# Hybrid decoder layer on eight cores: activations in one transfer ahead of the first weights, 19 dummy products for 8

### What is the reference?

```python
def layer(x, ...):
    h = rmsnorm(x, g_mix)
    z = h @ w_in                                   # 1024 x (512 + 512 + 128 + 128 + 2048)
    u, q, k, v, gl = jnp.split(z, SPLITS, axis=-1)
    a = pool_mix(u, pool_prefix, pos0, w_pool_grp, pool_scale)
    o, k_state, v_state = attend(q, k, v, sinks)
    ga, gb = jnp.split(jax.nn.sigmoid(gl), N_BRANCHES, axis=-1)
    mixed = ga * (a @ w_branch_pool) + gb * (o @ w_branch_attn)
    x = x + mixed @ w_out
    f, conv_state = conv_ffn(x, conv_prefix, g_ffn, w_up, conv_w, conv_b, w_down)
    x = x + f
    ...
# then y = rmsnorm(x, g_final)
```

### What was edited?

SyncE issues all of xT in one transfer, then pair 0 in two halves, then the whole pairs as before; the semaphores and the waits on them follow. TensorE runs 19 dummy products instead of 8. No product, layout or buffer of the layer is changed.

```diff
--- before.py
+++ after.py
@@ -75,7 +75,7 @@
 AUX = 3
 SCORES = 4
 
-WARM = 8
+WARM = 19
 
 Y_PARTS = [slice(0, 3), slice(3, 6), slice(6, KD)]
 
@@ -190,8 +190,8 @@
             return ctx.enter_context(nc.semaphore(name))
 
 
-        x_in = [sem(f"x_in{n}") for n in range(4)]
-        w_first = [sem(f"w_first{n}") for n in range(4)]
+        x_in = sem("x_in")
+        w_first = [sem(f"w_first{n}") for n in range(2)]
         w_in = [sem(f"w_in{n}") for n in range(RING)]
         vec_in, ident_in, table_in = sem("vec_in"), sem("ident_in"), sem("table_in")
         cache_in, pool_in, conv_in = sem("cache_in"), sem("pool_in"), sem("conv_in")
@@ -258,9 +258,9 @@
         def _(sp):
 
             first = weights[0].rearrange("p (t c) -> p t c", c=P)
-            for n in range(4):
-                sp.dma_start(xT[:, 2 * n:2 * n + 2, :], x[:, 2 * n:2 * n + 2, :]).then_inc(x_in[n], 16)
-                sp.dma_start(ring[:, 0, 4 * n:4 * n + 4, :], first[:, 4 * n:4 * n + 4, :]).then_inc(w_first[n], 16)
+            sp.dma_start(xT[:, :, :], x).then_inc(x_in, 16)
+            for n in range(2):
+                sp.dma_start(ring[:, 0, 8 * n:8 * n + 8, :], first[:, 8 * n:8 * n + 8, :]).then_inc(w_first[n], 16)
             for i in range(1, PAIRS):
                 if i >= RING:
 
@@ -291,8 +291,8 @@
 
                 pair, n = divmod(tile_no, 16)
                 if pair == 0:
-                    if n % 4 == 0:
-                        pe.wait_ge(w_first[n // 4], 16)
+                    if n % 8 == 0:
+                        pe.wait_ge(w_first[n // 8], 16)
                 elif n == 0:
                     pe.wait_ge(w_in[pair % RING], landed(2 * pair))
                 return ring[:, pair % RING, n, :]
@@ -486,7 +486,8 @@
             a.dma_start(vec[:, :], vectors).then_inc(vec_in, 16)
             for n in range(4):
                 rows = slice(2 * n, 2 * n + 2)
-                a.wait_ge(x_in[n], 16)
+                if n == 0:
+                    a.wait_ge(x_in, 16)
                 a.activation(sqx[:, rows, :], xT[:, rows, :], ACT.Square).then_inc(x_sq, 1)
 
             def rough_inverse_root(n, cols):
@@ -578,8 +579,8 @@
             dve.memset(eps[:, :], EPS).then_inc(ones_done, 1)
             dve.wait_ge(vec_in, 16)
             for k in range(KD):
-                if k % 2 == 0:
-                    dve.wait_ge(x_in[k // 2], 16)
+                if k == 0:
+                    dve.wait_ge(x_in, 16)
                 dve.tensor_scalar(xg[:, k, :], xT[:, k, :], vec[:, V_GMIX + k:V_GMIX + k + 1], None, ALU.mult)\
                     .then_inc(xg_done, 1)
                 if k >= 3 and k % 2:
```

### What does the profiler show before the change?

The page is one execution under the profiler, slowest core; times in us unless marked ns, Lnnn a source line. Parts: engine busy times, 40 slices in busy tenths (PEclk is TensorE's granted clock), DMA queues, the critical chain, the costliest instruction groups (busy, mean ns, idle before and its releaser), DMA issues.

```text
span 239.6 us, 4367 instructions; the slowest of 8 cores (237.0 to 239.6 us)
## 1 busy us (share of the span) xinstructions
PE 225.5 (94%) x1818; PEld 219.4 (92%) x1818; DVE 86.6 (36%) x274; ACT 56.0 (23%) x136; POOL 30.7 (13%) x73
## 2 busy tenths in 40 slices
PE   6769999999999999999999999999999999999960
PEld 5649999999799999999999999999999999999950
DVE  1424259615020432112645546455464611010021
ACT  3242006510011001242623324233242431010010
POOL 0004301970000002440000000000000202112100
PEclk9799999999999999999999999999999999999995
DMA  6999999999999999999999999999999940000002
GB/s 137 222 318 307 316 318 240 313 311 349 309 319 321 336 324 334 342 328 339 336 334 339 327 339 328 321 297 291 289 275 278 268 167 0 3 0 3 0 0 94
DMA packets 10675, 60.34 MB, mean 252 GB/s; under 512 B 1504, under 2 KB 2416, under 8 KB 3872
## 3 DMA queue, kind: packets, MB, share of 16 engines
q1 hardware_dynamic: 10080, 58.91, 78.4%
q0 software_dynamic: 288, 0.84, 1.3%
q10 hardware_dynamic: 288, 0.32, 0.4%
HBM read 58.66 MB, written 1.40 MB: 251 GB/s over the span
## 4 chain that ended last, share of the span: by engine, by line
PE 85%; DMA 5%; DVE 4%; ACT 3%; SPq 1%; issue 0%; DVEq 0%
PE PS L319 63%; PE PS L474 17%; DMA xT<-x 5%; ACT prob L512 2%; PE PS L370 1%; PE PS L424 1%; PE PS L397 1%; SPq L263 1%; ACT L518 1%; SPq L262 1%; DVE big L639 0%; DVE prob L632 0%; DVE yg L754 0%; PE PS L409 0%; PE PS L339 0%
## 5 line engine op out<-in xcount | busy, mean ns | idle before, releaser
L319 PE MATMUL PS<-h2g,ring 128*128 128x138 f32 x704 | 83.4, 280 | 0.0
L319 PEld LDWEIGHTS PS<-h2g,ring 128*128 128x128 f32 x704 | 83.2, 189 | 0.0
L474 PE MATMUL PS<-act,ring 128*128 128x138 f32 x352 | 41.7, 280 | 0.0
L474 PEld LDWEIGHTS PS<-act,ring 128*128 128x128 f32 x352 | 41.6, 190 | 0.0
L535 ACT ACTIVATE conv<-ext,vec 128x138 f32<-128x138 f32 x44 | 19.7, 494 | 52.1 <-DVE ext L717 52.1
L319 PEld LDWEIGHTS PS<-hn,ring 128*128 128x128 f32 x256 | 30.6, 189 | 1.3 <-issue 0.8
L319 PE MATMUL PS<-hn,ring 128*128 128x138 f32 x256 | 31.5, 281 | 0.2 <-ACT gates L518 0.2
L729 DVE SCALAR_TENSOR_TENSOR conv<-ext,vec,conv 128x138 f32<-128x138 f32 x88 | 27.7, 357 | 0.8
L716 DVE TENSOR_TENSOR ext<-PS,inv 128x138 f32<-128x138 f32 x22 | 6.6, 302 | 33.4 <-PE PS L319 33.3
L319 PE MATMUL PS<-xg,ring 128*128 128x138 f32 (+1 forms) x128 | 17.0, 289 | 0.1
L319 PEld LDWEIGHTS PS<-xg,ring 128*128 128x128 f32 x128 | 16.1, 189 | 1.0 <-issue 0.6
(11 more groups left out here) (133 smaller groups left out, 166.8 us busy)
## 6 DMA issues: line engine op xcount, KB each, us to landing
ring<-weights SPq DMA_DIRECT2D x53, 1024.0 KB, 18.4
xT<-x SPq DMA_DIRECT2D x4, 266.0 KB, 7.1
ring<-weights SPq DMA_DIRECT2D x4, 256.0 KB, 8.2
u<-uext POOLq DMA_DIRECT2D x1, 336.0 KB, 8.0
table<-tables SPq DMA_DIRECT2D x1, 297.0 KB, 13.8
wgrp<-pool_w SPq DMA_DIRECT2D x1, 256.0 KB, 17.0
y<-yg SPq DMA_DIRECT2D x1, 207.0 KB, 2.5
y<-yg ACTq DMA_DIRECT2D x1, 207.0 KB, 4.0
```

Of the source, the lines that this page charges most:

```text
L319: ins = pe.matmul(out, w, row(n), start=n == 0, stop=n == count - 1)
L474: ins = pe.matmul(acc(f"down{m}")[:, 0:OWN], w, act[:, k, :], start=k == 0, stop=k == NFF - 1)
```

### How long did it take before?

| | |
|---|---|
| time, median of 3 runs | 240.82 us (240.73 to 241.43) |
| time of the profiled execution | 241.39 us |
| its span, slowest core (core 2) | 239.6 us |
| spans of the 8 cores | 237.0 to 239.6 us |
| PE busy in the span | 225.5 us (94%) |
| PEclk in 40 slices | `9799999999999999999999999999999999999995` |
| DMA busy in 40 slices | `6999999999999999999999999999999940000002` |
| chain, by engine | PE 85%; DMA 5%; DVE 4%; ACT 3% |

### Did it help?

New time over old: 1.0104, so slower.

| | before | after |
|---|---|---|
| time, median | 240.95 us (240.73 to 241.43) | 243.60 us (243.36 to 243.92, three runs) |
| ratio | | 1.0104 (1.0074 to 1.0134) |
| profiled execution, its slowest span | 241.39, 239.6 us | 243.36, 240.9 us |
| first key product, by core | 6.64 to 9.04 us | 9.66 to 12.88 us |
| first query product, by core | 17.81 to 19.37 us | 17.36 to 23.26 us |

The change is slower by 1.0%. A fourth run of the changed kernel took 266.9 us, with two cores at a mean granted clock of 0.88 where the others had 0.98 or more, and is left out of the comparison; with it the median would be 243.76 us.

What follows compares the result with a forecast made beforehand. TensorE's chain to 230 us was taken as the bound, its query start set by the last activations' landing. Queries 2.9 us earlier, less perhaps 0.5 us, were put at 2.2 us: 240.8 to 238.6 us, range 236.8 to 241.0 us.

Steps and rivals of the forecast that it cites:

- An earlier start of the queries moves the end by about as much: First query product, 19.16 us on the slowest core: starting it earlier moves the end about equally, as TensorE hardly stops until 230 us.
- Larger rows bring the rate of the later pairs: First transfers: 250 to 300 GB/s from 2.2 us, activations at about 6.5 us, weight halves at 8.5 and 10.5 us.
- the forecast's query start: First query product on the slowest core: forecast at about 16.3 us, 2.9 us earlier than the 19.16 us before.
- the same sum: First half's landing to queries: 8.5 us, then 7.2 us of key and value products and 0.45 us for squares; about 16.3 us.
- a shared 0.5 us: Before the queries: perhaps 0.5 us of the gain lost to the dummies or the second weight pair, due by 16 us.
- Nineteen dummies end at 7.0 to 9.4 us: TensorE before the first key product: dummies end about when the first weight half lands and hold the clock up.
- The second pair of weights might hold the queries back: Query start: the second pair must land by 16 us; it or the dummies might take perhaps 0.5 us of the gain.
- The other side: First transfers at 190 GB/s: half at 10.3 us, lower clock 2.5 us, queries 20.5 us, time 242.1 us; slower chance 0.13.
- A chance of 0.13 for a loss: Whole kernel: the forecast's chance that the change is slower by over 0.3%, 0.13.

### Why was the prediction wrong: the first half of the weights landed 1 to 4 us late, and TensorE's clock fell?

The forecast was a gain of 2.2 us; the change lost about 2.6 us (243.60 against 240.95 us, ratio 1.0104, 1.0074 to 1.0134).

**The main cause.** The first key product must now wait for all activations and for half of the first pair of weights, 1.6 MB, where it used to wait for a quarter of each, 0.5 MB. On the core that started its queries last (core 3 before, core 5 after) this data was complete at 12.6 us, against 8.9 us, and the first product started at 12.73 us instead of 9.04 us. Seventeen products, 7.65 us at full pace, run from the first product to the queries. Before, they could begin with the first quarters and go on while later pieces landed: on core 2, the slowest by span, twelve of them had started by 14.12 us, before the last quarter of the activations was there at 14.70 us. Now none can start before half of the weights has landed. The latest query start was 23.26 us instead of 19.37 us: 3.69 us from the later first product, 0.2 us from the pace. The lower clock makes both kernels slow: after idling, the granted clock was 0.50 (1.2 instead of 2.4 GHz) on both of these cores, and it took 10.3 us before and 10.5 us after from the first product to the queries, where 7.65 us is the full pace. The added dummies were to save this and didn't, as the first product came 5.4 us after their end.

**What shows it.** With the new transfers alone, the dummies left at 8, the loss was there (243.45 us beside 241.61 us). With the 19 dummies alone it wasn't (241.42 us, ratio 0.9998). With 40 dummies on the changed kernel, which kept TensorE busy until the weights landed, every product ran at 0.45 us, the latest query start was 20.42 us, and the time was 242.18 us, 1.0023 times before (0.9999 to 1.0047). So the kernel with the late landing comes back near the time of before only by being spared a lower clock that the last core before still has; the lower clock costs 2.8 us of query start in the changed kernel and 1.3 to 1.9 us of time. With the first pair of weights in quarters again, behind the one transfer of the activations, the time was 242.55 us (1.0047): three cores started at 8.6 to 9.2 us, the slowest at 12.90 us, as with the halves. So the halves make about half of the loss; that the one transfer of the activations ahead makes the rest is argued, as no run split the activations again and kept the halves. With the weights first and the activations behind them it was 244.28 us (1.0163): the first product then waited for 2.1 MB.

Point by point:

- *An earlier start of the queries moves the end by about as much.* The direction holds: from the first query product to the issue of the last-but-one store of the output these two cores took 214.8 us, before and after. The size doesn't. In the two profiled executions the latest query start moved 3.89 us, the end of that core only 1.5 us (239.4 to 240.9 us), because the last two stores of the output landed in 4.0 and 4.5 us before and 2.3 and 2.1 us after. Before, the cores finished within 2.6 us of each other; after, they were spread over 5.8 us. Outside the longest span 0.7 us came on top (243.36 less 240.9 us, against 241.39 less 239.6 us), which no row explains.
- *Larger rows bring the rate of the later pairs: the activations at 6.5 us, the first half at 8.5 us, the second at 10.5 us.* **This step failed.** For the activations the rate came about right, 285 GB/s at 4 to 6 us, though their last parts landed at 7.7 to 9.7 us. For the weights it didn't: as they followed, the rate fell to 146 GB/s over 3 us on the slowest core, and the first half landed at 9.5 to 12.7 us. Low rates with small rows had been read as an effect of the rows' size; the same low rate came back with rows of 4 KB. In all, the transfers did get better: the whole first pair had landed by 11.2 to 14.0 us, against 13.7 to 15.6 us before. But the forecast's query start hangs on one landing, the first half's, with all seventeen products behind it. With 12.6 us for 8.5 us the same sum gives 20.3 us, 0.9 us behind the 19.37 us of before even at the full clock. The lower clock added 2.9 us, which the sum had at nothing, beyond a shared 0.5 us for its dummies and the second pair. Two slips are small: 8.5 us and 7.65 us make 16.15 us, not the 16.3 us stated, and 2.9 us less 0.5 us are 2.4 us, not 2.2.
- *Nineteen dummies end at 7.0 to 9.4 us, about when the weights land, and hold the clock up.* Their end was right, 7.1 to 8.5 us. They missed their purpose on the slow cores, as the first product came up to 5.4 us later. Three cores, idle for 1.3, 2.6 and 3.0 us (2, 7 and 4), ran all products at full pace; the other five, idle for 2.8 to 5.4 us, ran four to seven of their first seven products at or near half pace, core 6 after only 2.8 us of idling. The Trainium skill, page "TensorE: Matmul & The Clock Gate", section "What's actually happening", says that "the default state is throttled, and activity releases the throttle". The trace agrees: on core 5 the products started 0.9 to 1.0 us apart up to 18.18 us and 0.45 us apart from 18.78 us on, with nothing else changed.
- *The second pair of weights might hold the queries back.* It didn't: no core of the changed kernel waited for it.
- *The other side, with the old rate, the first half at 10.3 us and 2.5 us for the lower clock: 242.1 us.* This was the mechanism that came true, with both its parts. It was under-sized by the landing: 12.6 us, not 10.3 us (1.6 MB at its 190 GB/s from 2.2 us on would already be 10.7 us). The clock was near, 2.9 us. Its query start of 20.5 us was 2.8 us too early, its time only 1.5 us too low, as the faster final stores hid a part; that is luck. A chance of 0.13 for a loss was too little, as the eight cores before had mean rates of 132 to 202 GB/s between 4 and 10 us, and nothing but the rows' size was put forward to raise them.

**What stays open.** Why delivery falls to half for some 3 us when the first pair of weights is read. With the weights in second place six of eight cores moved 135 to 177 GB/s from 6 to 9 us. With the weights in first place one core moved 111 and 147 GB/s from 2 to 6 us; on the other seven no three microseconds up to 11 us fell below 184 GB/s. Rows of 2 KB and 4 KB both show it, and the rows' size can't be the whole reason: from 6 to 9 us one core moved the same 4 KB rows at 294 GB/s and another at 146. Contention of eight cores that read the same weights, a cost of the first read, and the start-up of the queues are all left; the small early read meant to separate them landed too late to do so.

### What carries over to other kernels?

When pieces of inputs are merged into larger transfers, sum up what the first consumer waits for, not only when the last byte lands: work that could start with the first small pieces must now wait, here 7.65 us of products behind a landing 3.7 us later. Take the landing from the slowest core's rows of the same data at the same time of the kernel, not from the rate of a later stage. And see that dummy products last until the first real product on the slowest core: here the clock fell on all four cores where they ended 3.7 to 5.4 us ahead of it, and with 40 dummies, which lasted to within 0.7 us of it, it stayed up on all eight.

### What did the runs show of the hardware that wasn't expected?

- A transfer's parts come in over a wide time. On core 5 after, the 16 parts of the first half of the weights landed between 10.2 and 12.6 us, those of the activations between 7.2 and 8.9 us. The product waits for the last. The Trainium skill, page "DMA: Bandwidth & Descriptors", section "Why a DMA increments its semaphore by 16 and not by 1", says the engines of a transfer finish independently and only the full 16 means that all data has landed; the 2.4 us between the first and the last part agree.
- A listed granted clock of 1.00 can mean that there is no entry. With 8 dummies on the changed kernel, core 0 waited 7.46 us and is listed with 1.00 from the start to 60 us, yet it began at half pace:

```profile
12.31 1.23 PE L339 MATMUL PS<-xg,ring 128*128 128x266 f32 x2 [7.46 <-DMA ring<-weights]
13.33 1.09 PE L342 MATMUL PS<-xg,ring 128*128 128x266 f32 x2
...
15.96 0.61 PE L339 MATMUL PS<-xg,ring 128*128 128x266 f32 x2
```

  That core's trace has its first clock entry only at 15.93 us, just where the pace doubles, and the view shows 1.00 where it has no entry. The same holds for the first dummies of every kernel, about 0.22 us for each half of a product at a listed clock of 1.00. The durations of like products are the surer sign.
- The last two stores took 2.0 to 2.3 us on all cores when these finished spread over 5.8 us, and 2.6 to 4.5 us when they finished within 1.7 or 2.6 us of each other; with 8 dummies on the changed kernel, the cores within 1.8 us, it was 2.2 to 3.3 us. So a core that was brought forward to the others gained less than its lead. That the stores meet one another is the likely reason; no run isolates it.
- A small transfer on another queue didn't overtake a large one here: 128 rows of 64 bytes, issued at 0.76 us, when the 1 MB of activations was issued at 0.75 us, landed 0.2 us behind them. The transfer next in its queue was issued beside the first half of the weights, at 1.19 us, and landed 0.2 us behind that, at 12.3 us on core 5, against 9.2 us without the small one.
